# The sample group's key scores in rounds of four sequences, their products in four column quarters at once

## The chip, the cores and the metric

The kernel runs on one core of one Trainium2 chip. The metric is device microseconds of one execution, the median of the runs.

## The reference, cut to what matters

One decoder layer is computed for a prompt of 512 tokens and for a sample group of 8 sequences with 4 new tokens each and 2048 cached rows (16 pages of 128 rows, found through a page table). The change is in the sample group's attention: the scores of the queries against the cached keys of head group A (a window of 512 rows and all 2048 rows, 2 key heads) and of head group C (2048 rows, one key head).

```python
s_s = einsum('bktgd,bktnsd->bktgns', qt, k_s) * scale + bias      # A, selected blocks of the 2048 rows
s_w = einsum('btkgd,bskd->btkgs', qg, kw) * scale + pair_bias     # A, window of 512 rows
s   = einsum('bthd,btkd->bthk', q, k_g) * HEAD_DIM ** -0.5 + bias # C
```

The kernel scores every cached row and masks afterwards what is not selected.

## The kernel before, in words

The work of the sample group's scores is cut into 112 blocks of 512 keys (list `sblocks`, L570 to L581). A block is for one sequence `b`, one quarter `q` of the 2048 rows (the window has one quarter) and one key head `k`. There are three units: `u=0` is group A for sequences 0 to 3, `u=1` is group A for sequences 4 to 7 (8 window blocks "win" and 32 cache blocks "slc" each), `u=2` is group C (32 blocks "c"). The PE order is the list `STEPS`: head 0 (8 win blocks), body 0 (32 slc), head 1 (8 win), turn 0 (the probabilities of unit 0 are transposed), body 1 (32 slc, with the value products of unit 0 between its blocks), head 2 (8 c), turn 1, body 2 (24 c, with the value products of unit 1), turn 2 and the value products of unit 2.

For a block n, `kb(n)` (L1445) waits for its keys in the tile `kn` and transposes four 128x128 pieces into PSUM bank 5 or 6 (L1450). ACT (bank 5) and DVE (bank 6) in turn copy the bank into a tile `kT` (`take_k`, L722). `kmm(n)` (L1457) multiplies the 32 query columns of the sequence with `kT` (L1463). The product's 32 output rows lie in column quarter `r = 32 * (b % 4)` of TensorE (for c, `32 * (b // 2)`). PE runs `kmm(n-1)` right after `kb(n)`.

The keys come in loads (list `kloads`): one slc load is 512 KB, four DMAs of one page each, and serves the two blocks of both key heads; one c load is 256 KB, four DMAs of a page, and serves one block. The SP queue issues them in the order of the list (`keys`, L911) into the four buffers `kn` (`NKR = 4`). Load m waits until the last block of load m - 4 has been transposed (`kb_tr`). The page's address comes from the page table: `page(b, i)` (L629) keeps the 16 entries of one sequence in registers of SP and reads them again whenever `b` is another than at the last call:

```python
def page(b, i):
    if held[0] != b:
        eng.load(regs, ptab[0:1, b * NPG:(b + 1) * NPG])
        held[0] = b
    return eng.snap(regs[i], min_val=0, max_val=NPOOL - 1)
```

That read is the TENSOR_LOAD of L631. After the c keys SP issues the c values of four sequences (L658) and the first weights of the output projection; POOL issues the other values (L654, L658).

Of the kernel before, what the change touches and what calls it, by code (L numbers as in the profile page):

```python
# [38 lines left out]
P = 128  # L39
# [4 lines left out]
DB, DT = 8, 4  # L44
# [7 lines left out]
AH, KVH, G = 8, 2, 4  # L52
# [137 lines left out]
def build(nc, I, O):  # L190
# [3 lines left out]
    with ExitStack() as ctx:  # L194
# [17 lines left out]
        def region(start):  # L212

            pos = [start]

            def place(name, rows, words, dt=F32):
                t = sb(name, rows, words, dt, at=pos[0])
                pos[0] += 4 * (-(-words // 8) * 8)
                assert pos[0] <= 229344, (name, pos[0])
                return t  # L220
            return place, pos
# [140 lines left out]
        at_, tpos = region(s2)  # L362
# [1 line left out]
        sbias = [sbias[0], sbias[0], sbias[1]]  # L364
        nbias = at_("nbias", P, 3 * TS)
        kn = [at_(f"kn{i}", P, 1024) for i in range(NKR)]
        kT = [at_(f"kT{i}", P, 512) for i in range(4)]
        vr = [at_(f"vr{i}", P, NPG * P) for i in range(NVR)]
        win_v = at_("win_v", P, 4 * 1024)
        sS = at_("sS", P, LS)  # L370
# [23 lines left out]
        bank = [ctx.enter_context(nc.psum_tensor(f"bank{i}", [P, 512], F32)) for i in range(8)]  # L394
# [67 lines left out]
        kb_mm = sem("kb_mm")  # L462
# [105 lines left out]


        sblocks, kloads = [], []  # L570
        for u in range(2):
            for kind, nq in (("win", 1), ("slc", 4)):
                for b in range(4 * u, 4 * u + 4):
                    for q in range(nq):
                        for k in range(KVH):
                            sblocks.append((u, kind, b, q, k, len(kloads)))
                        kloads.append((1 if kind == "win" else 4, len(sblocks) - 1, (u, kind, b, q)))
        for b in range(DB):
            for q in range(4):
                sblocks.append((2, "c", b, q, 0, len(kloads)))  # L580
                kloads.append((4, len(sblocks) - 1, (2, "c", b, q)))  # L581
        kneed, kc_ = [], [0] * NIX
        for m in range(32):
            kc_[m % NIX] += 64
# [137 lines left out]
        def take_k(eng, copy, n, gt, s):  # L722

            eng.wait_ge(kb_tr, gt + 1)
            if n >= 4:
                eng.wait_ge(kb_mm, 32 + n - 3)
            copy(kT[n % 4][:, :], bank[5 + gt % 2][:, :]).then_inc(s, 1)  # L727

        def unit_exps(eng, A, u, when):
            if when == "early":  # L730
# [340 lines left out]
        def _(pe):  # L1071
            mm, tr = nc.tensor.matmul, nc.tensor.transpose
# [47 lines left out]
            for n in range(NADA):  # L1120
# [4 lines left out]
                for k in range(KD):  # L1125
                    r = 32 * (k % 4)
                    last = mm(bank[4 + 2 * (n % 2)][r:r + 32, 0:CW], cpad[:, 32 * k:32 * k + 32], ada_w[:, k, :],  # L1127
                              start=(k < 4), stop=(k >= KD - 4), tile_position=(0, r))
# [65 lines left out]
            for j, (kind, b, t, c) in enumerate(jobs):  # L1194
                if j >= 2:
                    pe.wait_ge(m_free, j - 1)
                if j >= J0:
                    hh = v3(h_hi, "p (k t) -> p k t", t=TT)
                    hl = v3(h_lo, "p (k t) -> p k t", t=TT)
                    for k in range(KD):  # L1200
                        x = 2 * (j - J0) + k // 8
# [16 lines left out]
                n = NADA + c  # L1218
                wv = wchunk(n, cwidth[c])
                pe.wait_ge(w_in_[n % 2], need[n])  # L1220
                if kind in ROW_KINDS:
                    w = width(t)
                    for k in range(KD):
                        if k == 8:
                            hook(j)
                        last = mm(bank[2 * (j % 2)][0:w, 0:cwidth[c]], hT3[:, k, t * P:t * P + w], wv[:, k, :],  # L1226
                                  start=(k == 0), stop=(k == KD - 1))
# [26 lines left out]
            for kv in range(2):  # L1254
                pe.wait_ge(cr_x, kv + 1)
                for s in range(32):
                    if s % 16 == 0:
                        pe.wait_ge(w1p_in[2 * kv + s // 16], 16)
                    last = mm(bank[kv][0:NXP, 0:256], xpe[:, (32 * kv + s) * NXP:(32 * kv + s + 1) * NXP], w1P[kv][:, s * 256:(s + 1) * 256],
                              start=(s == 0), stop=(s == 31))  # L1260
# [143 lines left out]
            for n in range(18):  # L1404
                for i in range(8):
                    g = n - 1
                    if 0 <= g < 16:
# [7 lines left out]
                        for s in range(4 * i, 4 * i + 4):  # L1415

                            first = xth[g % 2][:, s % 16 * P + s // 16:s % 16 * P + s // 16 + 1]
# [22 lines left out]
            gt = 32  # L1440
# [13 lines left out]
            def kmm(n):  # L1454
                u, kind, b, q, k, m = sblocks[n]
                evacuated(kb_gt[n])
                if u < 2:  # L1457
                    r = 32 * (b % 4)
                    lhs, st_, sp_ = zq[:, u * 256 + k * P + r:u * 256 + k * P + r + 32], k == 0, k == 1
                else:  # L1460
                    r = 32 * (b // 2)
                    lhs, st_, sp_ = zq[:, 512 + 32 * b:512 + 32 * b + 32], b % 2 == 0, b % 2 == 1
                mm(bank[q][r:r + 32, :], lhs, kT[n % 4][:, :], start=st_, stop=sp_, tile_position=(0, r)).then_inc(kb_mm, 1)  # L1463

            def pv_tiles(o, cols, products):

# [47 lines left out]
            for step, u in STEPS:  # L1514
                if step == "head" and u >= 1:
                    pe.wait_ge(un_s, u)
                if step == "body" and u < 2:
                    pe.wait_ge(un_w, u + 1)
                if step == "turn":

                    if u >= 1:
                        pv(u - 1, 7)
                    pe.wait_ge(un_p, u + 1)
                    for src in pgroups(u):
                        kturn(gt, HD)
                        for i, (t, rows) in enumerate(src):
                            last = tr(bank[5 + gt % 2][0:rows, i * P:(i + 1) * P], t, ident)
                        last.then_inc(kb_tr, 1)
                        gt += 1
                    evacuated(gt - 1)  # L1530
                    evacuated(gt - 2)
                    if u == 2:
                        for x in range(DB):
                            pv(u, x)
                            if x >= 1:
                                c_sum(x - 1)
                        c_sum(DB - 1)
                    continue

                ns = blocks_of(step, u)  # L1540
                every = len(ns) // 6
                for n in ns:
                    kb(n)
                    if n > ns[0]:
                        kmm(n - 1)
                    y = n - ns[0] + 1
                    if step == "body" and u < 2 and y == 13:
                        pe.wait_ge(im_in, u + 1)
                        mm(bank[4][:, 192:192 + NCS], con[:, K_GRP:K_GRP + P], sC[:, 0:NCS], start=True, stop=True).then_inc(im_ps, 1)
                    if step == "body" and u >= 1 and y % every == 0 and y // every <= 6:  # L1550
                        pv(u - 1, y // every - 1)
                kmm(ns[-1])
                if u < 2:
                    col, kind = (32, 2) if step == "head" else (0, 0)
                    if step == "body":
                        pe.wait_ge(im_rd, u + 1)
                    for k in range(KVH):
                        last = mm(bank[4][:, col:col + TS], zq[:, u * 256 + k * P:u * 256 + (k + 1) * P], ksN[:, (kind + k) * TS:(kind + k + 1) * TS],
                                  start=(k == 0), stop=(k == 1))
                    if step == "head":  # L1560
                        for b in range(4):
                            for k in range(KVH):
                                c0 = ((4 * u + b) * KVH + k) * P
                                last = mm(bank[4][32 * b:32 * b + 32, 64:64 + NCS], zq[:, u * 256 + k * P + 32 * b:u * 256 + k * P + 32 * b + 32],
                                          kc[:, c0:c0 + NCS], start=(k == 0), stop=(k == 1), tile_position=(0, 32 * b))
                    last.then_inc(un_ps, 1)
                elif step == "body":
                    mm(bank[4][:, 0:TS], qf[:, :], ksN[:, 4 * TS:5 * TS], start=True, stop=True).then_inc(un_ps, 1)
                if step == "body" and u >= 1:
                    pv(u - 1, 6)  # L1570
# [811 lines left out]
```

## Time and profile before

| | |
|---|---|
| median of 3 runs | 2346.68 us (2344.83 to 2357.27) |
| span of the profiled execution | 2353.0 us |
| its own time | above its span; of the three runs only the one of 2357.27 us is |
| mean granted TensorE clock | 0.897 of 2.4 GHz |
| busy PE, DVE, ACT, POOL | 2062.9 (88%), 993.2 (42%), 543.7 (23%), 197.5 (8%) us |
| stretch of the 112 blocks | 1820.2 to 2076.2 us of the span |

Times inside the span are us from its first instruction. PE and PEld are TensorE's matmuls and weight loads; an fp32 product shows as two matmul rows. A `q` behind an engine's name (SPq) is its sequencer, which issues DMAs. What stands in brackets behind a row is how long the engine was idle before it, and on whom it waited. The granted clock is the share of 2.4 GHz: 1.0 or 0.5 (1.2 GHz).

### The profile page before, as it was taken

The page shows a single profiled execution, that of the slowest core. Times are in us where ns is not written, and L with a number is a line of the kernel's source. Part 1 is how long each engine was busy: PE and PEld are TensorE (multiplying, and loading weights), DVE is VectorE, ACT ScalarE, POOL GpSimd, SP SyncE. Part 2 cuts the span into 40 slices and gives each one's busy share as a digit, 9 for nine tenths or more (in the row PEclk, how much of TensorE's full clock was granted, in tenths as well). Part 3 has the DMA queues.
Part 4 walks back from the last instruction along what each step waited for, and adds up shares of the span by engine and source line. Part 5 has one row for each costly group of instructions (what it writes and reads, how often), then busy time and mean ns, then how long its engine had stood idle before and what let it go on. Part 6 is the DMA issues. An engine that isn't in the chain of part 4 may idle for free.

```text
span 2353.0 us, 34503 instructions
## 1 busy us (share of the span) xinstructions
PE 2062.9 (88%) x13663; PEld 1663.8 (71%) x13663; DVE 993.2 (42%) x1840; ACT 543.7 (23%) x1005; POOL 197.5 (8%) x360
## 2 busy tenths in 40 slices
PE   5558989999999999799797999989995978878997
PEld 2326867789999999477422999979994333347997
DVE  0020023445553576377713566666551233214332
ACT  2200001132221221144402344452320211113110
POOL 1100000010000000100020000000002004360000
PEclk8666999999999999879955999989997989978999
DMA  8995251113333342910122222332214566664431
GB/s 266 330 329 164 79 227 52 61 60 84 82 81 86 109 114 78 330 39 1 62 66 84 63 68 69 98 100 72 73 37 111 177 209 224 209 186 128 151 124 39
DMA packets 296626, 289.48 MB, mean 123 GB/s; under 512 B 35081, under 2 KB 282361, under 8 KB 295044
## 3 DMA queue, kind: packets, MB, share of 16 engines
q1 hardware_dynamic: 278178, 229.21, 32.0%
q0 software_dynamic: 18288, 58.07, 7.4%
q8 instruction: 109, 1.79, 0.3%
q14 instruction: 51, 0.42, 0.1%
HBM read 269.58 MB, written 30.44 MB: 128 GB/s over the span
## 4 chain that ended last, share of the span: by engine, by line
PE 79%; DMA 10%; DVE 5%; issue 2%; SPq 2%; ACT 2%; POOL 0%; POOLq 0%; DVEq 0%; ACTq 0%
PE bank L1226 10%; DMA wbuf<-in_w_ada_dram 6%; PE bank L1422 6%; PE bank L1211 6%; PE bank L1213 5%; PE bank L1212 5%; PE bank L1423 5%; PE bank L1424 5%; PE bank L1463 4%; PE bank L1597 3%; PE bank L1599 3%; PE bank L1598 3%; PE bank L1354 2%; PE bank L1384 2%; PE bank L1450 2%; DMA wbuf<-in_w_in_dram 2%
## 5 line engine op out<-in xcount | busy, mean ns | idle before, releaser
L1422 PE MATMUL bank<-xtl,w1hi 128*128 128x256 f32 x1024 | 309.9, 303 | 42.4 <-DVE xtl L2243 33.2
L1211 PE MATMUL bank<-h_lo,hw_hi 128*128 128x272 f32 x1024 | 299.8, 293 | 0.9 <-DVE h_lo L2008 0.9
L1423 PE MATMUL bank<-xth,w1lo 128*128 128x256 f32 x1024 | 297.4, 290 | 0.0
L1424 PE MATMUL bank<-xth,w1hi 128*128 128x256 f32 x1024 | 296.7, 290 | 0.0
L1213 PE MATMUL bank<-h_hi,hw_hi 128*128 128x272 f32 x1024 | 296.3, 289 | 0.0
L1212 PE MATMUL bank<-h_hi,hw_lo 128*128 128x272 f32 x1024 | 294.8, 288 | 0.0
L1226 PE MATMUL bank<-wbuf,hT 128*128 128x256 f32 (+3 forms) x1280 | 281.9, 382 | 9.7 <-DMA wbuf<-in_w_in_dram 9.7
L1226 PEld LDWEIGHTS bank<-wbuf,hT 128*128 128x128 f32 (+1 forms) x1280 | 222.6, 189 | 65.5 <-issue 21.5
L1422 PEld LDWEIGHTS bank<-xtl,w1hi 128*128 128x128 f32 x1024 | 201.2, 196 | 46.8 <-DVE xtl L2243 36.9
L2243 DVE TENSOR_TENSOR xtl<-bank,xth 128x512 fp32r<-128x512 f32 x128 | 137.1, 1074 | 185.8 <-ACT xth L1817 184.2
L1817 ACT CAST xth<-bank 128x512 fp32r<-128x512 f32 x128 | 137.0, 1075 | 315.0 <-PE bank L1384 315.0
L1423 PEld LDWEIGHTS bank<-xth,w1lo 128*128 128x128 f32 x1024 | 201.9, 197 | 0.4
L1424 PEld LDWEIGHTS bank<-xth,w1hi 128*128 128x128 f32 x1024 | 200.2, 196 | 0.0
L1211 PEld LDWEIGHTS bank<-h_lo,hw_hi 128*128 128x128 f32 x1024 | 192.7, 188 | 2.0 <-issue 1.4
L1212 PEld LDWEIGHTS bank<-h_hi,hw_lo 128*128 128x128 f32 x1024 | 193.0, 188 | 0.6
L1213 PEld LDWEIGHTS bank<-h_hi,hw_hi 128*128 128x128 f32 x1024 | 192.7, 188 | 0.0
L1597 PE MATMUL bank<-mix_lo,wo_hi 128*128 128x272 f32 x512 | 150.4, 294 | 5.8 <-DVE mix_lo L2321 5.8
L1598 PE MATMUL bank<-mix_hi,wo_lo 128*128 128x272 f32 x512 | 148.4, 290 | 0.0
L1599 PE MATMUL bank<-mix_hi,wo_hi 128*128 128x272 f32 x512 | 148.4, 290 | 0.0
L1450 PEld LDWEIGHTS bank<-con,kn 128*128 128x128 f32 x448 | 50.4, 148 | 137.7 <-issue 101.0
L1127 PE MATMUL bank<-wbuf,cpad 128*32 128x256 f32 x768 | 75.5, 561 | 76.1 <-DMA wbuf<-in_w_ada_dram 76.1
L1463 PE MATMUL bank<-kT,zq 128*32 128x512 f32 x224 | 122.4, 633 | 4.6 <-ACT kT L727 3.4
(382 smaller groups left out, 3012.0 us busy)
## 6 DMA issues: line engine op xcount, KB each, us to landing
wbuf<-in_w_ada_dram SPq DMA_DIRECT2D x24, 2048.0 KB, 10.0
hw_raw<-in_w_in_dram SPq DMA_DIRECT2D x64, 512.0 KB, 3.9
xnat<-in_cache_a_kv_dram SPq DMA_DIRECT2D x256, 128.0 KB, 2.2
wbuf<-in_w_in_dram SPq DMA_DIRECT2D x8, 2048.0 KB, 9.0
vr<-in_cache_a_kv_dram POOLq DMA_DIRECT2D x128, 128.0 KB, 3.7
kn<-in_cache_a_kv_dram SPq DMA_DIRECT2D x128, 128.0 KB, 2.3
wo<-in_w_out_dram SPq DMA_DIRECT2D x8, 2048.0 KB, 10.9
mix<-mixed SPq DMA_DIRECT2D x2, 4352.0 KB, 18.1
```

What stands on the lines that cost most here:

```text
L1211: mm(o, wh, hl[:, k, tc], start=(k == 0), stop=False)
L1212: mm(o, wl, hh[:, k, tc], start=False, stop=False)
L1213: last = mm(o, wh, hh[:, k, tc], start=False, stop=(k == KD - 1))
L1226: last = mm(bank[2 * (j % 2)][0:w, 0:cwidth[c]], hT3[:, k, t * P:t * P + w], wv[:, k, :], start=(k == 0), stop=(k == KD - 1))
L1422: mm(o, w1hi[:, cols], xl, start=(s == 0), stop=False)
L1423: mm(o, w1lo[:, cols], xh, start=False, stop=False)
L1424: last = mm(o, w1hi[:, cols], xh, start=False, stop=(s == 31))
L1463: mm(bank[q][r:r + 32, :], lhs, kT[n % 4][:, :], start=st_, stop=sp_, tile_position=(0, r)).then_inc(kb_mm, 1)
L1597: mm(o, wh[:, k, :], ml[:, k, cols], start=(k == 0), stop=False)
L1598: mm(o, wl[:, k, :], mh[:, k, cols], start=False, stop=False)
L1599: last = mm(o, wh[:, k, :], mh[:, k, cols], start=False, stop=(k == KD - 1))
L2243: V.tensor_tensor(lo, src, hi.bitcast(F32), ALU.subtract).then_inc(xt_d, 1)
```

## The change

The blocks are listed in rounds of four sequences: for a quarter `q`, the four blocks of key head 0 for four sequences, then the four of key head 1; for c, the blocks of sequences 0, 2, 4, 6 and then of 1, 3, 5, 7. The loads follow the same order, so that each load is of another sequence than the one before it, and a load's last block is four blocks behind its first one (slc and win). PE transposes four blocks, and the first of the next four, and then issues the four products, which lie in four different column quarters. `kT` has 8 buffers in place of 4; `kn` keeps 4.

```diff
-        kT = [at_(f"kT{i}", P, 512) for i in range(4)]
+        kT = [at_(f"kT{i}", P, 512) for i in range(8)]
...
+        def four_columns(u, kind, bs, q, heads):
+
+            first = len(kloads)
+            kloads.extend((1 if kind == "win" else 4, len(sblocks) + 4 * (heads - 1) + i, (u, kind, b, q)) for i, b in enumerate(bs))
+            for k in range(heads):
+                sblocks.extend((u, kind, b, q, k, first + i) for i, b in enumerate(bs))
+
         for u in range(2):
             for kind, nq in (("win", 1), ("slc", 4)):
-                for b in range(4 * u, 4 * u + 4):
-                    for q in range(nq):
-                        for k in range(KVH):
-                            sblocks.append((u, kind, b, q, k, len(kloads)))
-                        kloads.append((1 if kind == "win" else 4, len(sblocks) - 1, (u, kind, b, q)))
-        for b in range(DB):
-            for q in range(4):
-                sblocks.append((2, "c", b, q, 0, len(kloads)))
-                kloads.append((4, len(sblocks) - 1, (2, "c", b, q)))
+                for q in range(nq):
+                    four_columns(u, kind, range(4 * u, 4 * u + 4), q, KVH)
+        for q in range(4):
+            for par in range(2):
+                four_columns(2, "c", range(par, DB, 2), q, 1)
...
-            if n >= 4:
-                eng.wait_ge(kb_mm, 32 + n - 3)
-            copy(kT[n % 4][:, :], bank[5 + gt % 2][:, :]).then_inc(s, 1)
+            if n >= 8:
+                eng.wait_ge(kb_mm, 32 + 4 * (n // 4 - 1))
+            copy(kT[n % 8][:, :], bank[5 + gt % 2][:, :]).then_inc(s, 1)
...
                 for n in ns:
                     kb(n)
-                    if n > ns[0]:
-                        kmm(n - 1)
+                    if n > ns[0] and n % 4 == 0:
+                        for x in range(n - 4, n):
+                            kmm(x)
...
-                kmm(ns[-1])
+                for n in ns[-4:]:
+                    kmm(n)
```

On PE, at the start of body 0, the blocks stand like this before (L1450 transposes out of the key buffers kn0 to kn3 into bank 5 or 6, L1463 is the product of one block; kk_in is the landing of a load, kb_a and kb_d are the copies by ACT and DVE):

```order
L1450 MATMUL bank5<-con_49,kn0_179 128x128 [waits kb_a,kk_in0,un_w]
L1450 MATMUL bank5<-con_49,kn0_179 128x128 x3
L1450 MATMUL bank6<-con_49,kn0_179 128x128 [waits kb_d,kk_in0]
L1450 MATMUL bank6<-con_49,kn0_179 128x128 x3
L1463 MATMUL bank0<-kT0_183,zq_64 32x512 [waits kb_a]
L1450 MATMUL bank5<-con_49,kn1_180 128x128 [waits kb_a,kk_in1]
L1450 MATMUL bank5<-con_49,kn1_180 128x128 x3
L1463 MATMUL bank0<-kT1_184,zq_64 32x512 [waits kb_d]
```

and so with the change, where the lines are three higher:

```order
L1453 MATMUL bank5<-con_49,kn0_179 128x128 [waits kb_a,kk_in0,un_w]
L1453 MATMUL bank5<-con_49,kn0_179 128x128 x3
L1453 MATMUL bank6<-con_49,kn1_180 128x128 [waits kb_d,kk_in1]
L1453 MATMUL bank6<-con_49,kn1_180 128x128 x3
L1453 MATMUL bank5<-con_49,kn2_181 128x128 [waits kb_a,kk_in2]
L1453 MATMUL bank5<-con_49,kn2_181 128x128 x3
L1453 MATMUL bank6<-con_49,kn3_182 128x128 [waits kb_d,kk_in3]
L1453 MATMUL bank6<-con_49,kn3_182 128x128 x3
L1453 MATMUL bank5<-con_49,kn0_179 128x128 [waits kb_a,kk_in0]
L1453 MATMUL bank5<-con_49,kn0_179 128x128 x3
L1466 MATMUL bank0<-kT0_183,zq_64 32x512 [waits kb_a]
L1466 MATMUL bank0<-kT1_184,zq_64 32x512 [waits kb_d]
```

The first four blocks now read all four key buffers, the fifth block is the first one that is the last of its load, and the products stand four in a row behind it.

On SP, in the c keys, two loads stand like this before (L633 sets a register from the page table's entry, L923 is the DMA of a page):

```order
L633 ISA [waits kb_tr]
L923 DMA kn_182<-in_cache_c_kv_dram 128x128
L633 ISA
L923 DMA kn_182<-in_cache_c_kv_dram 128x128
L633 ISA
L923 DMA kn_182<-in_cache_c_kv_dram 128x128
L633 ISA
L923 DMA kn_182<-in_cache_c_kv_dram 128x128
```

and with the change:

```order
L634 TENSOR_LOAD ptab [waits kb_tr]
L636 ISA
L926 DMA kn_182<-in_cache_c_kv_dram 128x128
L636 ISA
L926 DMA kn_182<-in_cache_c_kv_dram 128x128
L636 ISA
L926 DMA kn_182<-in_cache_c_kv_dram 128x128
L636 ISA
L926 DMA kn_182<-in_cache_c_kv_dram 128x128
```

Every load of four pages now begins with a read of the page table. Before, one load in four did: 16 reads for the 64 loads of slc and c; now there are 64.

## Rows read from the trace of the kernel before

**Rows 1.** Timeline of 1854.5 to 1861 us, in body 0: start, length, engine, line.

```profile
1854.91 0.66 PE L1450 MATMUL bank<-con,kn 128*128 128x128 f32 x4
1855.49 1.04 PE L1463 MATMUL bank<-kT,zq 128*32 128x512 f32 x2
1855.66 0.69 DVE L727 COPY kT<-bank 128x512 f32<-128x512 f32 x1 [1.89 <-PE bank L1450]
1856.47 0.66 PE L1450 MATMUL bank<-con,kn 128*128 128x128 f32 x4
```

**Rows 2.** SP's waits, 1998 to 2072 us: who, on whom, us, times, longest.

```profile
SPq L631 <- PE bank L1450: 9.7, 3, 9.0
SPq L633 <- PE bank L1450: 0.4, 1, 0.4
```

**Rows 3.** Timeline of SP, 1996 to 2072 us, issues of one line merged.

```profile
1999.16 8.59 SPq L923 DMA_DIRECT2D kn<-in_cache_c_kv_dram  x16
2007.80 2.11 SPq L935 DMA_DIRECT2D win_v<-in_state_a_win_dram  x4
2011.12 59.36 SPq L923 DMA_DIRECT2D kn<-in_cache_c_kv_dram  x96
```

**Rows 4.** Chain that ended last, 1996 to 2072 us: start, length, what.

```profile
2015.02 0.33 SPq L923
2015.54 0.33 SPq L923
...
2020.63 0.97 SPq L631
2030.02 0.97 SPq L631
```

**Rows 5.** The line of the page table's read: count, min/median/max ns.

```profile
L631 SPq TENSOR_LOAD <-ptab x17: 967/972/982, 1822.2 to 2070.5; - x17
```

**Rows 6.** Timeline of SP, 1855.6 to 1861 us: eight issues of slc pages.

```profile
1856.75 4.06 SPq L921 DMA_DIRECT2D kn<-in_cache_a_kv_dram  x8
```

**Rows 7.** The slc pages' DMAs, 1840 to 1872 us, from issue to landing.

```profile
DMA to landing us min/median/max: 2.0/2.2/3.2
```

**Rows 8.** Timeline of PE, 1829 to 1840.4 us: head 0 and the start of body 0.

```profile
1830.45 0.65 PE L1450 MATMUL bank<-con,kn 128*128 128x128 f32 x4
...
1839.84 0.77 PE L1450 MATMUL bank<-con,kn 128*128 128x128 f32 x5 [2.62 <-DVE us L746]
```

**Rows 9.** Timeline of PE, 1890.5 to 1901.5 us: end of body 0.

```profile
1892.82 0.63 PE L1558 MATMUL bank<-ksN,zq 128*128 128x32 f32 x4
```

**Rows 10.** Timeline of PE, 1900.9 to 1911 us: head 1.

```profile
1900.99 1.97 PE L1450 MATMUL bank<-con,kn 128*128 128x128 f32 x8 [7.54 <-DVE us L788]
1903.62 1.92 PE L1463 MATMUL bank<-kT,zq 128*32 128x512 f32 x2 [0.66 <-ACT kT L727]
```

**Rows 11.** Timeline of PE, 1915.5 to 1926.4 us: end of head 1, start of body 1.

```profile
1917.54 0.63 PE L1558 MATMUL bank<-ksN,zq 128*128 128x32 f32 x4
...
1925.87 0.73 PE L1450 MATMUL bank<-con,kn 128*128 128x128 f32 x5 [3.30 <-issue]
```

**Rows 12.** Timeline of PE, 1988.5 to 1998 us: end of body 1, start of head 2.

```profile
1989.15 0.63 PE L1558 MATMUL bank<-ksN,zq 128*128 128x32 f32 x4
...
1997.32 0.88 PE L1450 MATMUL bank<-con,kn 128*128 128x128 f32 x6 [4.28 <-DVE us L788]
```

**Rows 13.** Chain that ended last, 1800 to 1996 us: one value product group.

```profile
1953.98 3.26 PE bank L1472 x46
```

**Rows 14.** Timeline of PE, 1955.3 to 1957.2 us: value products in four quarters.

```profile
1955.14 2.10 PE L1472 MATMUL bank<-vr,pT 128*32 128x256 f32 x29
```

**Rows 15.** Stretches: length, busy us of PE, PEld, DVE, ACT, POOL, granted clock, DMA share, GB/s.

```profile
1840.00:1893.00 53.00, 51.58 (x196) 18.49 (x195) 15.11 (x35) 10.30 (x20) 0.00 (x0) 0.97 0.60 189
2030.00:2044.00 14.00, 9.64 (x40) 3.73 (x38) 1.79 (x3) 1.76 (x3) 7.16 (x14) 1.00 0.78 245
2091.00:2105.00 14.00, 11.37 (x142) 7.75 (x142) 0.00 (x0) 1.06 (x4) 6.80 (x13) 0.50 0.47 132
```

More of the change, by code:

```diff
@@ L1462, in kmm @@
                     lhs, st_, sp_ = zq[:, 512 + 32 * b:512 + 32 * b + 32], b % 2 == 0, b % 2 == 1
-                mm(bank[q][r:r + 32, :], lhs, kT[n % 4][:, :], start=st_, stop=sp_, tile_position=(0, r)).then_inc(kb_mm, 1)
+                mm(bank[q][r:r + 32, :], lhs, kT[n % 8][:, :], start=st_, stop=sp_, tile_position=(0, r)).then_inc(kb_mm, 1)
             def pv_tiles(o, cols, products):
```

## The prediction

> **What bounds the kernel now.** I read the timeline of the block stretch first, then SP's waits, SP's own timeline and the chain that ended last.
>
> In the slc bodies PE sets the pace. A block's transposition runs from 1854.91 to 1855.49 us, its product to 1856.47 us, where the next block starts [rows 1]: a turn of 0.59, a product of 0.98, 1.57 us a block, 12.5 us for eight. PE is busy 51.58 of 53 us there [rows 15]. The product uses 32 of 128 columns of TensorE, and this is what the change attacks.
>
> In the c stage SP sets the pace. From 1998 to 2072 us SP waited 10.1 us in all, 9.0 of them in one wait for head 2 to start [rows 2]. Behind that it issued without a break: 16 DMAs, four for win_v, 96 more [rows 3]. These 112 DMAs are 28 c loads. Issues lie 0.525 us apart (2015.02 to 2015.54), and from one page table read to the next, at 2020.63 and 2030.02, 9.39 us pass for 16 issues [rows 4]. 16 times 0.525 is 8.40, so a read costs SP 0.99 us; the instruction alone shows 0.972 [rows 5]. In the slc stage issues are (4.06 - 0.33) / 7 = 0.53 us apart [rows 6]. A load with its own read thus takes SP 4 x 0.525 + 0.99 = 3.09 us (c) or 3.12 us (slc); without it 2.1.
>
> **The change part by part.** *c stage.* Of the 28 loads behind SP's last long wait 7 had a read, now all have: 21 x 0.99 = **+20.8 us** on a queue that never waits. Nothing covers it. Four buffers let SP run three loads ahead, 9.3 us, and a landing (2.2) with a turn (0.6), the release (0.7) and even a value product group of 3.26 us [rows 13] fits inside, so PE cannot hold SP up; the faster products gain nothing here. SP goes from the keys straight to the c values and the first output weights, so the tail moves along. A gain is excluded, since the queue is in order; a larger loss would need slower issues, for which nothing speaks.
>
> The DMA page of the Trainium skill (DMA: Bandwidth & Descriptors, Issuing engines are not separate DMA queues) says that the sequencer's time to start a DMA is usually small beside the DMA itself. Here it isn't, as the unbroken issues show [rows 3]; by that rule the extra reads would cost nothing, which is the first rival.
>
> *slc rounds.* A load is now held for both key heads, over eight blocks. The four buffers carry blocks 1 to 4 and are freed one by one at blocks 5 to 8, so the next four loads can only start behind block 5, and the fourth of them must land before the next round's block 4 and then block 5. A round is a closed ring: 0.7 us from block 5 to its release (the copy, which waits for the same signal, starts 0.75 us behind the block [rows 1]); SP 3 x 3.12 + 0.99 + 3 x 0.53 = 12.0 us to the start of the last issue; 2.2 us to land [rows 7]; 0.6 us for block 4's turn. That is **15.5 us** where PE took 12.5. The four products hide inside it.
>
> *Products in four quarters.* One row shows 29 passes of 256 columns in 2.10 us [rows 14]: 28 starts in 2.10 - 0.38 = 1.72 us, 0.061 us each. A 512-column product is two passes in 0.98 us [rows 1], 0.49 each, 0.245 for 256 columns: four run at once. A group of four thus costs 1.0 us (3.9 if they did not overlap) in place of 3.9.
>
> *Body 0.* Block 4 of head 0 needs the fourth window load. Before, that load's first block came one block behind 1830.45 [rows 8], unwaited; I take it at 1830.5. Block 5 follows at 1831.1, SP is released at 1831.8, the fourth slc load lands at 1846.0, and block 5 of the first round comes at 1846.6, well behind the body's old start at 1839.84. Three more rings give 1893.1. The rest is 5.5 us: turn and products 1.6, two evictions (0.75 + 0.69 each [rows 1]) 2.9, products 1.0. The body ends at 1898.6 against 1892.8 [rows 9]: +5.8. At half clock each ring's turn grows by 0.5 and the end by 3: +10.8. I take the middle, +8.3.
>
> *Head 1.* The 8.17 us of softmax between body 0 and head 1 [rows 9, 10] stay, and cover the window loads. Head 1 took 1900.99 to 1917.54 = 16.55 us [rows 10, 11]. Now it has 8 turns and two groups: 8.4 us at full clock, with the evictions between the turns, 11.8 at half (two turns in 1.97, one product in 1.92 [rows 10]). Its start runs at half clock already, so I take 11: -5.5 (bounds -8.1 and -4.7). The first loads of body 1 start behind its block 5 and need 0.7 + 12.0 + 2.2 us, against some 7 us left of head 1 and 8.3 us to body 1 [rows 11]: just hidden.
>
> *Body 1.* It took 1925.87 to 1989.15 = 63.3 us [rows 11, 12]; its value groups lay open between blocks. Now most fall into load waits. 2.9 us lead to the first block 5; behind it stands a value group, so block 6 comes 0.6 + 1.0 + 3.26 = 4.9 us later and holds SP 1.8 us: 17.3 for this ring. Then 15.5, 16.0 (with 0.5 for a small product) and an end of 6.0: 57.7 us, -5.6. At half clock this is 67 us, +3.9. Middle: -1.
>
> *Head 2* starts behind the same 8.17 us [rows 12]; its first four loads are there. The kT copies, ACT, DVE and POOL keep their instructions; eight kT buffers remove no wait that shows.
>
> **Sum:** +8.3 - 5.5 - 1.0 + 20.8, and +0.7 for a slower clock behind the last block (0 to 1.5): **+23 us**. All at full clock it is +12.9, all at half +32.3. Landings of 2.0 to 3.2 us [rows 7] over eight rings move the ends to +11 and +40. Against the profiled execution, whose span is 2353.0 and whose own time must be near the slowest run's 2357.27, that is 2380; it stood some 10 us above the median, so on the median of 2346.7 I forecast 2370.
>
> **The rivals.** *PE still sets the pace* (faster). If reads and issues cost SP's queue nothing beside the transfers, the c stage would keep its time and a ring would be 15.5 - 4.0 = 11.5 us. From +12.9 take 20.8 and some 4 us for seven rings: 2346.7 - 36 = 2311. It decides where SP finds its next load free before it has ended the last one; the unbroken c stage [rows 3] speaks against it. It is what the Trainium skill's rule on starting DMAs, cited above, would make of the change. Chance 0.04.
>
> *The bodies and heads give back more.* At full clock and shortest landings the sum is +11, within the 0.5% (11.7 us) that a measurement of this kernel can tell from no change: 2358. For it: the clock stayed 1.0 from 2030 to 2044 us with PE busy 9.64 of 14 [rows 15]. Chance 0.10.
>
> *The clock falls throughout.* PE would be busy for 0.6 us in each 3.1 us of the first half of a ring. From 2091 to 2105 us the clock was at 0.5 although PE was busy for 11.37 of 14 us [rows 15]. Price: +32 with normal landings, 2379, up to 2387 with slow ones. The Trainium skill (TensorE: Matmul & The Clock Gate, HAM oscillation) says that waits for loads between bursts of matmuls bring the lower clock back, which speaks for this rival; rows 15 show both outcomes. Chance 0.20.
>
> *The products don't overlap*, so that the change does not do what it says: a group costs 3.9. Block 6 then waits for it in each ring, and the heads' and bodies' ends grow by 2.9 a group: some +28 on top, 2398. Rows 14 speak against it. Chance 0.03.
>
> **How the numbers follow.** The forecast case, +12 to +32, has the remaining 0.63. Slower by over 0.5%: 0.63 + 0.20 + 0.03 = 0.86. Same: 0.10. Faster: 0.04. The range goes from the second rival's 2358 to the clock rival's upper 2387.
>
> **What would show it.** SP's read of the page table stands 65 times, not 17, among the 112 blocks and behind them. In body 2 the blocks come 3.1 us apart, each waiting for a c load. In the slc bodies four blocks wait 2.5 us each for a load, then four run through; rings are 15 to 16.5 us. The four products' rows start within 0.1 us. Body 0 is longer, head 1 shorter. It is wrong if SP waits for PE in body 2, if slc rings take under 13 us, or if the last key is issued less than 15 us later than before.

## The result, and the profile after

The changed kernel took 2383.89 us (median of 4 runs, 2377.66 to 2391.81), the kernel before 2351.51 (4 runs). The ratio is 1.0157, 95% interval [1.0117, 1.0197]: slower by 37 us, as the two profiled spans say too (37.1; the two medians lie 32.4 apart), where +23 was forecast. The time lies inside the forecast range, but the loss is 60% larger than the forecast sum. The profiled execution is the slowest of the four: 2391.81 us, span 2390.1, against 2357.27 and 2353.0 before.

The page's busy times and the first line of its chain that ended last, after the change, and that line before:

```profile
PE 2028.3 (85%) x13663; PEld 1680.2 (70%) x13663; DVE 993.1 (42%) x1840; ACT 544.2 (23%) x1005; POOL 197.2 (8%) x360
...
PE 75%; DMA 11%; DVE 5%; SPq 4%; issue 2%; ACT 2%; POOL 0%; POOLq 0%; DVEq 0%; ACTq 0%
```

```profile
PE 79%; DMA 10%; DVE 5%; issue 2%; SPq 2%; ACT 2%; POOL 0%; POOLq 0%; DVEq 0%; ACTq 0%
```

TensorE lost 34.6 us of busy time (2062.9 before), since the products of four blocks now run at once, and the kernel still got longer. In the chain SP's queue went from 2% to 4%, the DMAs from 10% to 11% and TensorE from 79% to 75%: time went into waits for loads. In the list of waits from 1800 to 2130 us (us in total, times, longest) TensorE's matmuls and weight loads stand behind keys:

```profile
PE bank L1453 <- DMA kn<-in_cache_a_kv_dram: 46.5, 21, 4.6
PEld bank L1453 <- DMA kn<-in_cache_c_kv_dram: 39.9, 20, 4.0
```

In the same list of the kernel before, no wait for the slc keys stands, and this is the largest one for the c keys:

```profile
PEld bank L1450 <- DMA kn<-in_cache_c_kv_dram: 16.1, 12, 2.3
```

**Where it went.** Five marks cut the stretch into pieces: the first key transposition, the product with ksN that ends head 0, body 0, head 1 and body 1, and the one that ends body 2. Timeline of TensorE after the change, at these marks:

```profile
1819.92 0.87 PE L1453 MATMUL bank<-con,kn 128*128 128x128 f32 x3 [26.10 <-DMA kn<-in_state_a_win_dram]
1837.63 0.63 PE L1563 MATMUL bank<-ksN,zq 128*128 128x32 f32 x4
1906.54 0.63 PE L1563 MATMUL bank<-ksN,zq 128*128 128x32 f32 x4
1927.04 0.63 PE L1563 MATMUL bank<-ksN,zq 128*128 128x32 f32 x4
2007.23 0.63 PE L1563 MATMUL bank<-ksN,zq 128*128 128x32 f32 x4
2113.87 0.64 PE L1573 MATMUL bank<-ksN,qf 128*128 128x32 f32 x2
```

The differences of these starts, and the same for every kernel of this study (us; the last column is from the last mark to the end of the span; "body" contains the wait ahead of it):

| kernel | head 0 | body 0 | head 1 | body 1 | head 2 and body 2 | rest |
|---|---|---|---|---|---|---|
| before | 15.8 | 56.8 | 24.7 | 71.6 | 87.0 | 276.9 |
| changed | 17.7 | 68.9 | 20.5 | 80.2 | 106.6 | 276.3 |
| changed, second profile | 17.7 | 68.9 | 20.5 | 78.7 | 105.6 | 274.5 |
| e1 old order, a read per load | 15.8 | 56.9 | 24.7 | 71.6 | 106.1 | 276.4 |
| e2 one read for four loads | 11.9 | 57.6 | 20.9 | 68.0 | 88.1 | 276.8 |
| e3 small value loads | 18.1 | 69.0 | 20.4 | 73.3 | 106.4 | 277.6 |
| e4 one product at a time | 20.0 | 72.1 | 23.7 | 82.9 | 106.5 | 275.6 |
| e5 eight buffers | 17.9 | 46.8 | 21.1 | 56.9 | 112.2 | 276.5 |
| e6 eight buffers, one read | 12.0 | 41.3 | 20.3 | 57.7 | 97.4 | 276.7 |
| e7 clock kept up | 18.0 | 64.5 | 20.9 | 76.2 | 106.5 | 276.9 |
| e9 = e6, the mix earlier | 12.3 | 41.5 | 20.5 | 54.4 | 90.3 | 277.7 |

The change costs 1.9 + 12.1 - 4.2 + 8.6 + 19.6 - 0.6 = 37.4 us by this table. The first mark itself lies anywhere from 1803.7 to 1820.2 us in these profiles, ahead of the blocks whose order is changed; so stretches are compared, not ends.

**The sample group** does what was forecast. SP's timeline, 2014 to 2105 us, and its page table reads from 1820 to 2110 us (min/median/max ns):

```profile
2014.03 15.54 SPq L926 DMA_DIRECT2D kn<-in_cache_c_kv_dram  x17
2029.62 2.07 SPq L938 DMA_DIRECT2D win_v<-in_state_a_win_dram  x4
2032.93 72.23 SPq L926 DMA_DIRECT2D kn<-in_cache_c_kv_dram  x92
```

```profile
L634 SPq TENSOR_LOAD <-ptab x65: 967/971/992, 1831.6 to 2108.3; - x65
```

The 65 reads stand there (17 before [rows 5]), and 92 issues (23 loads) take 72.23 us, 3.14 a load; before, 96 issues took 59.36 [rows 3]. The prediction called itself wrong if SP waited for PE here. From 2033 to 2106 us it did so three times, for 2.2 us in all, so the queue was all but unbroken.

**The slc bodies** hold what was not forecast. TensorE in body 0 after the change, 1863.9 to 1883 us, one ring:

```profile
1863.93 1.97 PE L1453 MATMUL bank<-con,kn 128*128 128x128 f32 x8 [2.41 <-DMA kn<-in_cache_a_kv_dram]
1865.83 1.94 PE L1466 MATMUL bank<-kT,zq 128*32 128x512 f32 x8
...
1871.07 0.66 PE L1453 MATMUL bank<-con,kn 128*128 128x128 f32 x4 [0.67 <-DMA kn<-in_cache_a_kv_dram]
1871.66 1.06 PE L1466 MATMUL bank<-kT,zq 128*32 128x512 f32 x8
1873.87 0.66 PE L1453 MATMUL bank<-con,kn 128*128 128x128 f32 x4 [1.14 <-DMA kn<-in_cache_a_kv_dram]
1877.35 0.66 PE L1453 MATMUL bank<-con,kn 128*128 128x128 f32 x4 [2.83 <-DMA kn<-in_cache_a_kv_dram]
1880.74 1.97 PE L1453 MATMUL bank<-con,kn 128*128 128x128 f32 x8 [2.73 <-DMA kn<-in_cache_a_kv_dram]
1882.63 1.94 PE L1466 MATMUL bank<-kT,zq 128*32 128x512 f32 x8
```

The ring is as drawn: four waits for loads, then four blocks at once. It takes 1880.74 - 1863.93 = 16.8 us, not 15.5. Where the 1.3 us lie is seen from SP's read behind block 5 (first start, us) and the landing of the last page, out of the chain that ended last:

```profile
L634 SPq TENSOR_LOAD <-ptab x1: 970/970/970, 1865.9 to 1865.9; - x1
1878.45 2.25 DMA kn<-in_cache_a_kv_dram
```

Block 4's turn took 0.9 us (half of the first row), the release of the buffer 1.1, SP 12.5 to the start of the last issue, the landing 2.3; the forecast had 0.6, 0.7, 12.0 and 2.2. The rows also say at which clock: at the ring's hinge the eight transpositions of blocks 4 and 5 take 1.97 us, against 0.66 for four in the rows between and 1.09 for eight in e7 below. Four products take 1.06 at the full and 1.94 at the low clock, so they do run four at once: one product alone takes 0.98 at the full clock [rows 1]. The clock by stretches after the change (length, busy us of PE, PEld, DVE, ACT, POOL, granted clock, DMA share, GB/s):

```profile
1842.00:1882.00 40.00, 21.28 (x115) 12.50 (x114) 6.86 (x13) 6.49 (x12) 0.00 (x0) 0.76 0.42 129
1942.00:1982.00 40.00, 24.88 (x186) 15.37 (x182) 7.12 (x16) 5.15 (x10) 17.20 (x32) 0.73 0.64 211
```

0.97 before [rows 15] became 0.76. Body 1 is slower still. Its ring from 1958 to 1981 us:

```profile
1958.61 1.97 PE L1453 MATMUL bank<-con,kn 128*128 128x128 f32 x8 [1.90 <-DMA kn<-in_cache_a_kv_dram]
...
1974.64 1.11 PE L1453 MATMUL bank<-con,kn 128*128 128x128 f32 x4 [3.92 <-DMA kn<-in_cache_a_kv_dram]
1978.95 1.11 PE L1453 MATMUL bank<-con,kn 128*128 128x128 f32 x4 [3.20 <-DMA kn<-in_cache_a_kv_dram]
...
1980.57 1.09 PE L1453 MATMUL bank<-con,kn 128*128 128x128 f32 x4
```

Block 5 starts here at 1959.5 (the second half of the first row) and at 1980.57: 21.0 us. The starts of every fourth transposition give all rings, from block 5 to block 5:

| kernel | body 0 (us) | body 1 (us) |
|---|---|---|
| forecast, full clock | 15.5, 15.5, 15.5 | 17.3, 15.5, 16.0 |
| changed | 16.5, 16.8, 18.2 | 20.6, 21.0, 19.0 |
| e3 small value loads | 16.5, 16.9, 18.2 | 18.4, 18.2, 17.3 |
| e7 clock kept up | 15.9, 16.5, 15.5 | 21.3, 19.6, 17.4 |
| e5 eight buffers | 7.5, 10.0, 14.4 | 11.9, 11.0, 16.1 |

Landing of the slc pages (the view of the line that issues them), in body 0, 1842 to 1900 us:

```profile
DMA to landing us min/median/max: 2.0/2.1/3.8
```

and in body 1, 1938 to 1990 us:

```profile
DMA to landing us min/median/max: 2.0/2.8/5.3
```

In body 1 POOL brings the values of unit 0 at the same time.

### The profile page after: what moved, and what is told of

Read it like the earlier page. It is cut to its first block, busy times and chain, and to the rows that moved or that the text cites. A ratio compares the mean times of both kernels' runs of the same rounds, so it can differ in the third digit from the quotient of the medians.

```text
span 2390.1 us, 34547 instructions
## 1 busy us (share of the span) xinstructions
PE 2028.3 (85%) x13663; PEld 1680.2 (70%) x13663; DVE 993.1 (42%) x1840; ACT 544.2 (23%) x1005; POOL 197.2 (8%) x360
## 4 chain that ended last, share of the span: by engine, by line
PE 75%; DMA 11%; DVE 5%; SPq 4%; issue 2%; ACT 2%; POOL 0%; POOLq 0%; DVEq 0%; ACTq 0%
PE bank L1229 10%; PE bank L1425 6%; DMA wbuf<-in_w_ada_dram 5%; PE bank L1214 5%; PE bank L1216 5%; PE bank L1215 5%; PE bank L1426 5%; PE bank L1427 5%; PE bank L1602 3%; PE bank L1603 3%; PE bank L1604 3%; PE bank L1357 2%; PE bank L1387 2%; DMA wbuf<-in_w_in_dram 2%; PE bank L1130 2%
## 5 line engine op out<-in xcount | busy, mean ns | idle before, releaser
L1425 PEld LDWEIGHTS bank<-xtl,w1hi 128*128 128x128 f32 x1024 | 201.5, 197 | 46.8 <-DVE xtl L2248 36.9
L1453 PE MATMUL bank<-con,kn 128*128 128x128 f32 x448 | 93.5, 360 | 136.1 <-DMA kn<-in_cache_a_kv_dram 46.5
L1453 PEld LDWEIGHTS bank<-con,kn 128*128 128x128 f32 x448 | 67.7, 184 | 178.2 <-issue 58.8
## 6 DMA issues: line engine op xcount, KB each, us to landing
wo<-in_w_out_dram SPq DMA_DIRECT2D x8, 2048.0 KB, 11.3
```

The costliest lines, as they stand in the source:

```text
L1425: mm(o, w1hi[:, cols], xl, start=(s == 0), stop=False)
L1453: last = tr(bank[5 + gt % 2][:, i * P:(i + 1) * P], kn[m % NKR][:, i * w + k * P:i * w + (k + 1) * P], ident)
```

## The experiments

Each ran beside the kernel before on the same chip; its ratio is to that. Theory after the result: in the sample group the reads alone count; in the bodies the ring counts, and is longer than forecast by the low clock at its hinge and by landings that the values delay. Rivals: the new order itself, not the reads, slows the sample group; the products don't overlap; the landings or the evictions would hold the bodies without the ring.

**e1, the reads alone.** The kernel before, with one line in the loop over loads, so that the old order reads the table for every load:

```diff
+            page.held = held
...
                 for m, (_, last, (lu, kind, b, q)) in enumerate(kloads):
...
+                    page.held[0] = None
```

> The kernel before, with one thing of the change alone: SP reads the page table anew for each slc and c load (64 reads instead of 16), order and products as before. Theory of the reads: each read costs SP 0.99 us on its queue. The c stage, where SP never waits, grows by 21 x 0.99 = 21 us (head 2's first block to the end of body 2: 78.8 to 98 to 100 us); in the slc bodies a load then takes SP 3.12 us and PE needs 3.13 us for its two blocks, so they grow by 0 to 3 us each. In all +21 to +25 us, ratio 1.009 to 1.011. Rival (the c stage lost its time through the lower clock or the order of the blocks, the reads lie beside the transfers): no change, 0.998 to 1.002.

Measured 2366.54 us, ratio 1.0103 [1.0069, 1.0137]. The stretch of the sample group became 106.1 us, the others stayed within 0.1. SP's timeline of this kernel, 1988 to 2090 us:

```profile
2007.06 75.53 SPq L925 DMA_DIRECT2D kn<-in_cache_c_kv_dram  x96
```

59.36 before [rows 3], +16.2 for 96 issues. Reads with no change of order or of products give the whole loss of that stretch, +19.1 of +19.6; and the bodies, where TensorE set the pace, hide them.

**e2, the reads taken away.** The changed kernel, with a copy of the page table in the order of the loads, from which one read brings 16 entries for four loads:

```diff
+        ptR = at_("ptR", 1, 2 * DB * NPG, I32)
...
+            def page4(u, b, q, i):
+                o = (q * DB + 4 * u) * 4 if u < 2 else DB * NPG + (2 * q + b % 2) * 16
+                if four[0] != o:
+                    sp.load(regs, ptR[0:1, o:o + 16])
+                    four[0] = o
+                return sp.snap(regs[4 * (b % 4 if u < 2 else b // 2) + i], min_val=0, max_val=NPOOL - 1)
...
-                        r = page(b, 4 * q + i)
+                        r = page4(u, b, q, i)
```

> The changed kernel, with one read for four loads: a second copy of the page table is laid out in the order of the rounds, so that one read of 16 entries serves the four loads of a round. 64 reads become 16 again. Theory of the reads: the c stage goes back from 98.5 to about 79 us, and each of the eight rings of the slc bodies loses 3 reads, 3.0 us (the rings of body 0 from 16.5 and 16.8 to 13.5 to 13.8 us). In all some -44 us against the changed kernel, which is about -7 us against the kernel before: ratio 0.994 to 1.000. Rival (the rings are set by the landings and by the lower clock, with the reads hidden beside them): only the c stage comes back, ratio 1.006 to 1.009.

Measured 2342.18 us, ratio 0.9989 [0.9971, 1.0006]. SP's timeline, 1990 to 2066 us, and its reads, 1816 to 2064 us:

```profile
1999.82 59.92 SPq L942 DMA_DIRECT2D kn<-in_cache_c_kv_dram  x96
```

```profile
L922 SPq TENSOR_LOAD <-ptR x16: 967/972/1157, 1825.5 to 2050.0; - x16
```

96 issues take 59.92 us, as before. The sample group is back at 88.1, and body 0 falls by 11.3 us, since three reads of four also leave its closed ring. The rival that the order slows the sample group falls. The five stretches are 9.4 us shorter than before together, and the median 2.6 (interval -6.8 to +1.4); where the rest lies, ahead of the first mark or in the spread of single profiles, is open.

**e3, the values' traffic.** The changed kernel with small value loads from the fifth on: they bring 16 of each page's 128 rows, and the kernel leaves the other rows out:

```diff
-                    eng.dma_start(slot[:, i * 256:(i + 1) * 256], ca[bass.ds(r, 1), :, 3, :, :].rearrange("a p h c -> (a p) (h c)")).then_inc(s, 16)
+                    rows = P if m < NVR else 16
+                    eng.dma_start(slot[0:rows, i * 256:(i + 1) * 256], ca[bass.ds(r, 1), 0:rows, 3, :, :].rearrange("a p h c -> (a p) (h c)")).then_inc(s, 16)
```

> The changed kernel, where the value loads of group A from the fifth on move 16 of each page's 128 rows (the rest of the rows is left out; issues, signals and products stay). Theory of the collision: in body 1 the fourth load of a ring landed 4.3 to 5.3 us behind its issue instead of 2.2, because POOL's value loads run at the same time; without their bytes all slc loads land in 2.0 to 2.6 us, the rings of body 1 shrink from 20.6, 21.1 and 19.0 to about 18, 16.5 and 17 us, and body 1 from 71.9 to 62 to 65 us. Ratio 1.011 to 1.013 instead of 1.0157. Rival (the long landings come from the burst of SP's own loads or from the lower clock): landings and rings stay, ratio 1.015 to 1.017.

Measured 2375.24 us, ratio 1.0156 [1.0111, 1.0201]. The ratio misses what the theory expected; it is as without the edit. The stretches are finer: body 1 lost 6.9 us (5.4 against the second profile of the changed kernel), the other four moved by 0.4 at most, and the rings of body 1 by 2.3, 2.8 and 1.7. The landing in body 1 (1922 to 1975 us):

```profile
DMA to landing us min/median/max: 2.0/2.2/3.0
```

So the values lengthen the rings of body 1 by some 2 us each; 6 us of 2380 is less than these intervals can tell.

**e4, one product at a time.** The changed kernel's order, loads and buffers, with each product issued behind the next block's turn:

```diff
-                    if n > ns[0] and n % 4 == 0:
-                        for x in range(n - 4, n):
-                            kmm(x)
+                    if n > ns[0]:
+                        kmm(n - 1)
```

> The changed kernel, but each block's product is issued right behind the next block's transposition, as before the change, so that no four stand together; the order of blocks and loads and the 8 kT buffers stay. Theory (SP sets the c stage, the ring of loads the bodies): the c stage stays at 98 to 99 us although PE does four times the product time there; in the slc rings one product of 1.0 to 1.9 us comes between blocks 4 and 5, so rings grow by 1 to 2 us, the bodies' ends by 2 us each, and head 1 from 12.3 to about 16.5. In all +14 to +22 us against the changed kernel, ratio 1.021 to 1.026. Rival (PE's products set the pace in the c stage too): the c stage grows by 24 x 0.73 us = 18 us on top, ratio above 1.03.

Measured 2391.16 us, ratio 1.0217 [1.0187, 1.0246]. The stretches lose 2.3, 3.2, 3.2, 2.7 and, in the sample group, nothing, so the rival, that products set the pace there, falls. Products in four quarters are worth some 11 us in the heads and bodies. The rings of body 0 grew by 0.2 to 0.5 us and not by the 1 to 2 expected. One reason shows in the trace: with more work on TensorE the granted clock from 1842 to 1880 us was 1.00, against 0.77 in the changed kernel. So the 11 us are what is left after what the quarters cost in clock. TensorE in body 0 of this kernel:

```profile
1856.88 1.05 PE L1466 MATMUL bank<-kT,zq 128*32 128x512 f32 x2
1857.86 0.66 PE L1453 MATMUL bank<-con,kn 128*128 128x128 f32 x4
```

0.98 us a product again, where the group of four takes 1.06.

**e8, the changed kernel once more**, for the spread of the table.

> The changed kernel once more, for a second profile of it. If the stages differ between kernels by what the kernels do, the five marked stretches come out as in the first profile within 0.5 us each: first key block to end of head 0 17.7 us, from there to the end of body 0 68.9, of head 1 20.5, of body 1 80.2, to the product that ends body 2 106.6. If instead they vary from run to run, differences of a few us between kernels in these stretches mean nothing. Ratio to the kernel before 1.013 to 1.019 either way.

Measured 2377.16 us, ratio 1.0155 [1.0115, 1.0194]. Head 0, body 0 and head 1 agree within 0.1 us; body 1 came out 1.5 lower and the sample group 1.0, outside the 0.5 expected. So in these two, differences under 2 us say nothing.

**e5, the ring opened.** Eight key buffers for units 0 and 1, four of them in the space of the mix, which is loaded back later:

```diff
+        kn += [sb(f"kn{4 + i}", P, 1024, at=base_free - 4 * KD * TT + 4096 * i) for i in range(4)]
...
+            def kslot(m):
+                return m % 8 if m < 40 else m % 4
...
+                    if m == 44:
+                        sp.wait_ge(kb_tr, kb_gt[79] + 1)
+                        sp.dma_start(mix[:, :], d_mix).then_inc(mx_io, 16)
...
-                if (step, u) == ("head", 1):
-                    sp.dma_start(mix[:, :], d_mix).then_inc(mx_io, 16)
```

> The changed kernel with eight key buffers instead of four for units 0 and 1 (the load of the mix moves back to the sample group's keys); a read of the page table for every load, as in the changed kernel. Theory, the four slots come back together only after the fifth turn of eight, so release, landing and turn are paid once a ring: with eight slots SP never waits and a ring is 4 loads x 3.1 us of SP = 12.4 us instead of 16.5 to 21; the stretch of body 0 falls from 68.9 to 52-56 us and that of body 1 from 80.2 to 58-64, the sample group's stays at 105-107; ratio 1.000 to 1.006. Rival, the slow landings and the half clock hold the ring whatever the slots: body 0 stays above 64 and body 1 above 74, ratio 1.011 or more.

Measured 2339.0 us, ratio 0.9988 [0.9968, 1.0008], a little under what the theory gave. Bodies of 46.8 and 56.9 us, below its 52 and 58: SP's first slc issue stands at 1802.5 us, ahead of the first key transposition at 1805.4, and the four rings from block 5 of head 0 (1816.1) to the last block 5 (1862.8) take 46.7 us, 11.7 each, below the 12.4 of the theory, since SP had issued loads ahead. SP's timeline:

```profile
1814.83 44.37 SPq L935 DMA_DIRECT2D kn<-in_cache_a_kv_dram  x55
```

The ring was the bodies' bound, with every read still in place. The sample group went to 112.2, above the 105 to 107 of the theory and 5.6 more than in the changed kernel: the mix now stands among its loads, and TensorE waits 13.8 us once for the c keys.

**e6, ring open and one read.** Both edits together.

> Eight key buffers for units 0 and 1 and one read of the page table for four loads. Theory, reads and slots are all that the new order costs: SP's ring is 4 loads x 2.35 us = 9.4 us, the stretch of body 0 40-48 us (before 56.8), of body 1 50-58 (before 71.6), of the sample group 86-89 (before 87.0); ratio to the kernel before 0.984 to 0.992. Rival, evictions or the values' loads set the bodies' pace once the ring is gone: body 0 at 55 or more and body 1 at 66 or more, ratio 0.994 to 1.000.

Measured 2313.92 us, ratio 0.9889 [0.9853, 0.9926]. Bodies as the theory had them, so the rival, that evictions or value loads set their pace, falls; the sample group at 97.4, not 86 to 89. The waits from 1930 to 1995 us show one that is new:

```profile
PE bank L1479 <- DMA kn<-in_cache_c_kv_dram: 14.0, 1, 14.0
```

SP's timeline there, then the list of DMA issues from 1950 to 1980 us (KB, median us to landing):

```profile
1954.27 0.34 SPq L944 DMA_DIRECT2D mix<-mixed  x1
1955.79 15.21 SPq L953 DMA_DIRECT2D kn<-in_cache_c_kv_dram  x16
```

```profile
mix<-mixed SPq DMA_DIRECT2D x1, 4352.0 KB, 14.4
```

The key pages issued right behind the mix, 1955 to 1960.5 us, by the view of their line:

```profile
DMA to landing us min/median/max: 13.9/14.4/15.6
```

**e7, the clock.** The changed kernel, with spare transpositions in TensorE's waits:

```diff
+                    if step == "body" and u < 2 and n - ns[0] >= 8:
+                        for x in range((0, 4, 8, 8, 0, 0, 0, 0)[(n - ns[0]) % 8]):
+                            tr(bank[4][:, 320:320 + P], ident, ident)
                     kb(n)
```

> The changed kernel with spare transposes on TensorE in the waits of bodies 0 and 1 (4 before the second block of every ring, 8 before the third and the fourth, from the second ring on, written to unused columns of bank 4). Theory, half a clock costs each ring about 1.0 us (turn 0.91 instead of 0.59, release and products likewise): the granted clock between 1842 and 1880 us rises from 0.77 to over 0.9, body 0 falls from 68.9 to 65-67 us and body 1 from 80.2 to 76-78.5; ratio 1.011 to 1.014. Rival, the loads' landings hide the slower clock: both bodies within 1 us of before, or longer by the spare work; ratio 1.015 or more.

Measured 2374.63 us, ratio 1.0145 [1.0105, 1.0184], just above what the theory gave (1.011 to 1.014). Body 0 lost 4.4 us, a little more than the theory's 65 to 67 allow, and body 1 4.0, inside its range (2.5 against the second profile). By rings it is uneven: in body 0 they lost 0.6, 0.3 and 2.7 us and the end behind them 0.8; of the 2.7, 1.6 is a last load that landed 3.8 us after its issue in the changed kernel and 2.2 here, for a reason that stays open (in the second profile of the changed kernel this ring is as long, 18.2, though that load landed in 2.6: there one issue of SP took 1.67 us in place of 0.33). That leaves some 2.8 us of body 0 to the clock. The third ring, all at the full clock, took the 15.5 us of the forecast. In body 1 the spare work kept the clock only in part, 0.83 from 1940 to 1980 us, so its 4.0 us is not the whole price of the clock there. The clock in the stretch that the expectation names, and at the hinge of a ring, behind spare transpositions (L1548), the two turns that took 1.97 us (blocks 4 and 5):

```profile
1842.00:1880.00 38.00, 22.92 (x166) 14.38 (x165) 10.80 (x29) 5.87 (x10) 0.00 (x0) 1.00 0.43 137
```

```profile
1867.20 1.04 PE L1548 MATMUL bank<-con 128*128 128x128 f32 x8
1870.24 1.09 PE L1453 MATMUL bank<-con,kn 128*128 128x128 f32 x8 [2.00 <-DMA kn<-in_cache_a_kv_dram]
1871.26 1.46 PE L1466 MATMUL bank<-kT,zq 128*32 128x512 f32 x8
```

More work on TensorE made the kernel's bodies shorter: 1.09 us for the two turns, at 1.00 granted. The Trainium skill (TensorE: Matmul & The Clock Gate, HAM oscillation) says that waits for loads between bursts bring the lower clock back; this trace (1.00 granted with the waits filled) and that of the changed kernel (0.76 with the waits empty) agree.

**e9, the mix earlier.** In e6 the two waits of SP change places. (The mix is 4.35 MB, as the row above says; the 2 MB of the expectation were wrong.)

```diff
-                    if kprev[m] is not None:
-                        sp.wait_ge(kb_tr, kb_gt[kloads[kprev[m]][1]] + 1)
                     if m == 44:
                         sp.wait_ge(kb_tr, kb_gt[79] + 1)
                         sp.dma_start(mix[:, :], d_mix).then_inc(mx_io, 16)
+                    if kprev[m] is not None:
+                        sp.wait_ge(kb_tr, kb_gt[kloads[kprev[m]][1]] + 1)
```

> The kernel of one read for four loads and eight key buffers, with the load of the mix put ahead of SP's wait for the first slot of the sample group instead of behind it. Theory: in the kernel without this edit TensorE waits 14.0 us once for the sample group's fifth load, because SP waits for a turn of head 2 until 1954, issues the 2 MB of the mix and then four key loads that land 15 us after issue behind them; the buffers of the mix are free at 1945 already. So the stretch of the sample group falls from 97.4 to 87-90 us, the other stretches stay within 1 us, ratio 0.982 to 0.988. Rival, the 2 MB then meet the first four loads and the values instead, and the wait only moves: the stretch stays above 94, ratio 0.987 or more.

Measured 2313.64 us, ratio 0.9851 [0.9800, 0.9902] to a kernel before that took 2350.3 beside it. The sample group fell to 90.3 us, just above the 87 to 90 of the theory, and body 1 by 3.3, where the theory had the other stretches within 1 us; that fall was not taken apart. The wait became 7.2 us (1920 to 1990 us):

```profile
PE bank L1479 <- DMA kn<-in_cache_c_kv_dram: 7.2, 1, 7.2
```

This is the best version found: faster than the kernel before by 1.5%, and its products in quarters are those of the change. Its median is that of e6 though, and the intervals of the two ratios overlap; that it beats e6 is shown for the stretches only.

## Why the prediction was right in sign and short in size

| term | forecast (full to half clock) | measured |
|---|---|---|
| body 0, with head 0 | +8.3 (+5.8 to +10.8) | +14.0 |
| head 1 | -5.5 (-8.1 to -4.7) | -4.2 |
| body 1 | -1.0 (-5.6 to +3.9) | +8.6 |
| sample group | +20.8 | +19.6 |
| behind it | +0.7 | -0.6 |
| sum | +23 | +37 |

- *The sample group* was right, in mechanism and size (19.6 for 20.8): e1 puts the reads in alone, e2 takes three of four out alone.
- *Four at once* was right: 1.06 us for four products, and e4 without it costs 11 us more, none of it in the sample group.
- *The closed ring* was right as a mechanism: e5 opens it, keeps every read, and the bodies lose 22.1 and 23.3 us.
- *The ring's size is the step that failed*: "That is 15.5 us", with "I take the middle" between the clocks. Rings were 16.5 to 18.2 us in body 0 and 19.0 to 21.0 in body 1, five of the six beyond the prediction's own sign of 15 to 16.5. Both bodies ended beyond their half-clock bound, and head 1, at -4.2, just beyond its own. Two terms of the ring were mis-sized.
- First, the clock. The middle stands for the stage's mean, and the mean was right (0.76 and 0.73); but a ring is made of its slow part. Blocks 4 and 5, behind the waits, run in the low clock and set when the slots come back: the turn and the release took 2.0 us for the forecast 1.3, and in e7's third ring at the full clock the sum came out at 15.5. The blocks that run in the full one are not on the path.
- Second, the landing. "2.2 us to land [rows 7]" was read in body 0, where POOL brings nothing, and used for body 1. The kernel before shows another one in its own body 1, 1925 to 1985 us:

```profile
DMA to landing us min/median/max: 2.0/3.4/6.5
```

  There the buffers hid it; in the new ring each late last load counts.
- *What the runs give to each.* Above the sum at full clock, body 0 lost 14.0 - 5.8 = 8.2 us and body 1 8.6 + 5.6 = 14.2. e7 takes 4.4 and 4.0 (or 2.5) of it back, 1.6 of these by a landing; e3 takes 5.4 to 6.9 out of body 1. Some 8 of the 22 us are in neither: 2.4 lie in the first ring, from head 0 into body 0, which took 17.9 us (17.7 in e7, which has no spare work there). Of these, 1.0 is a single issue of SP, the first row here, from SP's timeline in that ring, beside a usual one from the next:

```profile
1836.43 1.34 SPq L924 DMA_DIRECT2D kn<-in_cache_a_kv_dram  x1
1850.61 0.33 SPq L924 DMA_DIRECT2D kn<-in_cache_a_kv_dram  x1
```

  Such an issue of over 1 us stands in every kernel of this study, a few times among the 256 key pages; why stays open. The rest of the 8 us was not taken apart. The range held in part by luck: 37 is more than the +32.3 of the low clock throughout, and only the allowance for slow landings, up to 3.2 us where 5.3 came, covers it. By its time the result lies where the clock rival was priced (2379 to 2387, chance 0.20).
- *The rivals.* That TensorE would still set the pace falls with e1 and with the unbroken issues. The Trainium skill (DMA: Bandwidth & Descriptors, Issuing engines are not separate DMA queues) calls the time to start a DMA usually small beside the DMA. Here an issue, 0.53 us, is small beside its landing, 2.0 us in the median from 2014 to 2106 us; but landings overlap and issues do not, so four issues and a read, 3.1 us a load, bound the sample group.

## What to carry to other kernels

Before loads are reordered, count what the issuing engine pays for each, register reads too: a queue that is already the bound charges every one of them in full, and a gain on the engine behind it is worth nothing there. When a buffer comes back only after a whole group, the loads form a ring; its length is set by the slowest landing of that very stage and by the clock at the ring's own hinge, not by the stage's medians and means. More buffers or fewer reads, each edited alone, tell in one run each which of them it is.

## What the hardware showed that was not expected

Spare work shortened a stage: 20 more transpositions a ring, in TensorE's waits, left body 0 4.4 us shorter, some 2.8 of it by the clock. And in e6 key pages of 64 KB issued 1.5 us and more behind the mix landed 13.9 to 15.6 us after their issue, where such pages took 2.6 in the median before (1800 to 2080 us) and 3.1 in e2, at the same place without the mix (1990 to 2010 us). In e9, with the mix issued 12 us ahead of those pages, TensorE's wait halved. So a bulk transfer can delay the small ones issued behind it, even where nothing waits for the bulk; POOL's value pages moved at the same time, and their share was not told apart.
